# Projecting the 352 latent-attention columns as one group

## The diff under test

The 352 columns become one weight tile `mla_w` laid over slots 0 and 1 of the stream buffer. Its chunks 0 to 3 are loaded in the place of unit mla_a and chunks 4 to 7 in the place of unit mla_b; each load's own counting stays. The chunk loop multiplies all 352 columns at once, for the sample tiles into two jobs (mla.0 and mla.1, two tiles each, one tile to half a buffer), and then for the prompt tile into job mla.p. The separate pass over 96 columns is gone. The last job of both units is now mla.p.

```diff
-LAST_JOB[("in", "mla_a")], LAST_JOB[("in", "mla_b")] = "mla_a.p", "mla_b"
+LAST_JOB[("in", "mla_a")] = LAST_JOB[("in", "mla_b")] = "mla.p"
...
+        mla_w = carve(stream_r, 0, KD, MLA_IN)
...
+                if which in ("mla_a", "mla_b"):
+                    rows_ = slice(0, KD // 2) if which == "mla_a" else slice(KD // 2, KD)
+                    src = in_h[bass.ds(l, 1), :, rows_, MLA_AT:MLA_AT + MLA_IN]
+                    sp.dma_start(mla_w[:, rows_, :], src.rearrange("l p k n -> (l p) k n")).then_inc(s_unit[n % NSTREAM], 16)
+                    return
...
-                w = next_unit(l)
-                W.claim(pe, l, "mla_a.s")
-                o = bank(W, "mla_a.s")
+                next_unit(l)
+                for job in ("mla.0", "mla.1"):
+                    W.claim(pe, l, job)
                 for k in range(KD):
                     if k == 2:
                         W.taken(pe, l, f"{which}.w1")
+                    if k == KD // 2:
+                        next_unit(l)
                     if k >= 4:
                         T.taken(pe, l, f"{which}.{k}")
                     for t in range(TS):
-                        ins = mm(o[:, t * GW:(t + 1) * GW], hT[:, k, t * P:(t + 1) * P], w[:, k, 0:GW],
-                                 start=(k == 0 and t % 2 == 0), stop=(k == KD - 1 and t % 2 == 1))
+                        o = bank(W, f"mla.{t // 2}")[:, t % 2 * HALFW:t % 2 * HALFW + MLA_IN]
+                        ins = mm(o, hT[:, k, t * P:(t + 1) * P], mla_w[:, k, :], start=(k == 0), stop=(k == KD - 1))
+                        if k == KD - 1 and t % 2:
+                            W.finish(ins)
...
-                W.claim(pe, l, "mla_a.p")
+                W.claim(pe, l, "mla.p")
                 for k in range(KD):
-                    ins = mm(bank(W, "mla_a.p")[:, 0:GW], hT[:, k, SAMPLE:NTOK], w[:, k, 0:GW], start=(k == 0), stop=(k == KD - 1))
+                    ins = mm(bank(W, "mla.p")[:, 0:MLA_IN], hT[:, k, SAMPLE:NTOK], mla_w[:, k, :], start=(k == 0), stop=(k == KD - 1))
                 W.finish(ins)
...
-                        if arg == "mla":
-                            token_major(l, None, width=MLA_B, jobs=(("mla_b", range(NT)),))
```

More of the change, by code:

```diff
@@ L61 @@
 IN_AT = dict(u=0, vg=256, ca=512, cg=768, rq=1024, rk=1280, rv=1536, rgf=1792, rgb=2048, mla_a=2304, mla_b=2560)
-MLA_B = QL + KL + ROPE - GW
+MLA_AT = IN_AT["mla_a"]
 MOD_FIRST, MOD_UNITS = 8, 24
@@ L153 @@
     elif _k == "in":
-        W_JOBS += ["mla_a.s", "mla_a.p", "mla_b"] if _a == "mla" else [f"{_a}.s", f"{_a}.p"] if _a in TOKEN_MAJOR else [f"{_a}.0", f"{_a}.1"]
+        W_JOBS += ["mla.0", "mla.1", "mla.p"] if _a == "mla" else [f"{_a}.s", f"{_a}.p"] if _a in TOKEN_MAJOR else [f"{_a}.0", f"{_a}.1"]
         T_JOBS += ["ktok.0", "ktok.1", "ktok.p"] if _a == "rk" else []
@@ L226 @@
 LAST_JOB = {("in", g): (f"{g}.p" if g in TOKEN_MAJOR else f"{g}.1") for g in IN_AT}
-LAST_JOB[("in", "mla_a")], LAST_JOB[("in", "mla_b")] = "mla_a.p", "mla_b"
+LAST_JOB[("in", "mla_a")] = LAST_JOB[("in", "mla_b")] = "mla.p"
+assert UNITS.index(("in", "mla_a")) % NSTREAM == 0 and UNITS.index(("in", "mla_b")) % NSTREAM == 1
 LAST_JOB.update({("out", i): f"o.{TS - 1}" for i in range(NSTREAM)})
@@ L660, in load_unit @@
                     return
+                if which in ("mla_a", "mla_b"):
[3 more added lines that the diff above has]
+                    return
                 lo = IN_AT[which] if kind == "in" else which * GW
-                w = MLA_B if which == "mla_b" else GW
-                src = {"in": in_h, "out": out_h}[kind][bass.ds(l, 1), :, :, lo:lo + w]
-                sp.dma_start(stream[:, n % NSTREAM, :, 0:w], src.rearrange("l p k n -> (l p) k n")).then_inc(s_unit[n % NSTREAM], 16)
+                src = {"in": in_h, "out": out_h}[kind][bass.ds(l, 1), :, :, lo:lo + GW]
+                sp.dma_start(stream[:, n % NSTREAM], src.rearrange("l p k n -> (l p) k n")).then_inc(s_unit[n % NSTREAM], 16)
             def load_params(l):
@@ L906, in norm_into_mla @@
                         turn_prompt(l, which, k - 4)
-                W.finish(ins)
                 for k in (KD, KD + 1):
                     T.taken(pe, l, f"{which}.{k}")
-                W.claim(pe, l, "mla_a.p")
+                W.claim(pe, l, "mla.p")
                 for k in range(KD):
-                    ins = mm(bank(W, "mla_a.p")[:, 0:GW], hT[:, k, SAMPLE:NTOK], w[:, k, 0:GW], start=(k == 0), stop=(k == KD - 1))
+                    ins = mm(bank(W, "mla.p")[:, 0:MLA_IN], hT[:, k, SAMPLE:NTOK], mla_w[:, k, :], start=(k == 0), stop=(k == KD - 1))
                 W.finish(ins)
@@ L925, in feature_major, with token_major @@
                     W.finish(ins)
-            def token_major(l, g, width=GW, src=hT, jobs=None):
+            def token_major(l, g):
                 w = next_unit(l)
-                for job, tiles in (jobs or ((f"{g}.s", range(TS)), (f"{g}.p", [CTX]))):
+                for job, tiles in ((f"{g}.s", range(TS)), (f"{g}.p", [CTX])):
                     W.claim(pe, l, job)
@@ L933, in token_major @@
                         for k in range(KD):
-                            ins = mm(o[:, n * width:(n + 1) * width], src[:, k, t * P:(t + 1) * P], w[:, k, 0:width], start=(k == 0), stop=(k == KD - 1))
+                            ins = mm(o[:, n * GW:(n + 1) * GW], hT[:, k, t * P:(t + 1) * P], w[:, k, :], start=(k == 0), stop=(k == KD - 1))
                     W.finish(ins)
@@ L1569, in _ @@
                     elif kind == "in":
-                        if arg == "mla":
-                            token_major(l, None, width=MLA_B, jobs=(("mla_b", range(NT)),))
-                        elif arg in TOKEN_MAJOR:
+                        if arg in TOKEN_MAJOR:
                             token_major(l, arg)
-                        else:
+                        elif arg != "mla":
                             feature_major(l, arg)
@@ L1791, in _ @@
                         if arg == "mla":
-                            out(W, l, "mla_a.s", mla[:, 0:TS, 0:GW], bank(W, "mla_a.s").rearrange("p (t n) -> p t n", t=TS))
-                            out(W, l, "mla_a.p", mla[:, CTX, 0:GW], bank(W, "mla_a.p")[:, 0:GW])
-                            out(W, l, "mla_b", mla[:, :, GW:MLA_IN], bank(W, "mla_b")[:, 0:NT * MLA_B].rearrange("p (t n) -> p t n", t=NT))
+                            for i in range(2):
+                                out(W, l, f"mla.{i}", mla[:, 2 * i:2 * i + 2, :], bank(W, f"mla.{i}").rearrange("p (t n) -> p t n", t=2)[:, :, 0:MLA_IN])
+                            out(W, l, "mla.p", mla[:, CTX, :], bank(W, "mla.p")[:, 0:MLA_IN])
                         elif arg == "ca":
@@ L2107, in latents @@
             def latents(l):
-                W.taken(dve, l, "mla_a.p")
-                W.taken(dve, l, "mla_b")
+                W.taken(dve, l, "mla.1")
+                W.taken(dve, l, "mla.p")
                 link(V.tensor_tensor(lat_sq, mla[:, :, 0:QL + KL], mla[:, :, 0:QL + KL], ALU.mult))
@@ L2663, in _ @@
             with pool.Fori(0, DEPTH) as l:
-                W.wait(pool, l, "mla_a.s")
+                W.wait(pool, l, "mla.1")
                 settle(pool)
```

## The program it belongs to

```python
D_MODEL = 1024
MLA_Q_LORA, MLA_KV_LORA, MLA_ROPE = 192, 128, 32      # 352 columns
...
h = rms_norm(x, lw['norm1_g']) * (1 + sc1) + sh1
u, vg, ca, cg, rq, rk, rv, rgf, rgb, cq, ckv_raw, kpe = jnp.split(h @ lw['w_in'], splits, axis=-1)
...
y_d, ckv, kpe = latent_attention(cq, ckv_raw, kpe, ...)
```

## The kernel as it stood

| | |
|---|---|
| median of 3 runs | 2031.99 us (2027.08 to 2032.46) |
| span of the profiled execution | 2028.7 us |
| TensorE matmul busy | 1917.0 us (94%) |
| VectorE busy | 525.9 us (26%) |
| ScalarE busy | 407.4 us (20%) |
| shares of the chain that ended last | PE 60%, DMA 31%, DVE 4%, issue 2%, ACT 2% |

### Profiler output for the unedited kernel

The page is one execution under the profiler, slowest core; times in us unless marked ns, Lnnn a source line. Parts: engine busy times, 40 slices in busy tenths (PEclk is TensorE's granted clock), DMA queues, the critical chain, the costliest instruction groups (busy, mean ns, idle before and its releaser), DMA issues.

```text
span 2028.7 us, 35396 instructions
## 1 busy us (share of the span) xinstructions
PE 1917.0 (94%) x14938; PEld 1099.8 (54%) x14938; DVE 525.9 (26%) x1209; ACT 407.4 (20%) x917; POOL 160.2 (8%) x140
## 2 busy tenths in 40 slices
PE   5999999999999999999989999989999999999997
PEld 3756677894343434444465657778634444444442
DVE  1267123523010101111132932253411110101113
ACT  2231232223010101010132224232211010101012
POOL 0000001101011111111000000020000110101010
PEclk8999998998999999999999999999989999999998
DMA  8313122239989999999953122224698999999995
GB/s 318 104 52 116 42 84 86 107 156 374 358 349 389 406 391 405 390 403 394 409 195 128 43 92 74 83 66 198 239 358 304 397 397 399 396 401 397 401 403 206
DMA packets 119787, 533.18 MB, mean 263 GB/s; under 512 B 13328, under 2 KB 46224, under 8 KB 70288
## 3 DMA queue, kind: packets, MB, share of 16 engines
q1 hardware_dynamic: 104880, 503.89, 62.8%
q0 software_dynamic: 11712, 22.29, 5.0%
q10 hardware_dynamic: 3104, 5.67, 0.7%
HBM read 506.48 MB, written 25.33 MB: 262 GB/s over the span
## 4 chain that ended last, share of the span: by engine, by line
PE 60%; DMA 31%; DVE 4%; issue 2%; ACT 2%; SPq 1%; DVEq 0%; POOLq 0%; ACTq 0%
DMA ring<-w_up 28%; PE wide L1417 10%; PE wide L1404 9%; PE wide L924 9%; PE wide L934 8%; PE wide L1217 6%; PE turned L861 2%; DMA ring<-w_mod 2%; PE narrow L1449 2%; PE wide L901 2%; PE wide L1053 1%; PE narrow L826 1%; PE wide L1467 1%; PE narrow L1240 1%; DMA ring<-w_down 1%
## 5 line engine op out<-in xcount | busy, mean ns | idle before, releaser
L1404 PE MATMUL wide<-ring,ht 128*64 128x512 f32 x2048 | 457.7, 600 | 20.9 <-DMA ring<-w_up 18.3
L1404 PEld LDWEIGHTS wide<-ring,ht 128*64 128x64 f32 x2048 | 157.7, 138 | 313.9 <-issue 311.0
L1417 PE MATMUL wide<-ring,ht 128*32 128x256 f32 x3840 | 213.8, 380 | 0.0
L2472 DVE TENSOR_TENSOR ht<-ht,wide 128x512 f32<-128x512 f32 (+1 forms) x62 | 34.7, 559 | 650.2 <-ACT ht L1986 462.3
L924 PE MATMUL wide<-ht,stream 128*128 128x128 f32 (+1 forms) x640 | 176.9, 438 | 0.0
L1417 PEld LDWEIGHTS wide<-ring,ht 128*32 128x32 f32 x3840 | 122.0, 110 | 100.4 <-issue 23.4
L934 PE MATMUL wide<-stream,ht 128*128 128x256 f32 (+1 forms) x800 | 157.8, 359 | 0.0
L934 PEld LDWEIGHTS wide<-stream,ht 128*128 128x128 f32 x800 | 139.5, 191 | 16.7 <-issue 0.8
L1986 ACT ACTIVATE ht<-wide 128x512 f32<-128x512 f32 x32 | 19.1, 597 | 615.4 <-PE wide L1404 615.4
L924 PEld LDWEIGHTS wide<-ht,stream 128*128 128x128 f32 x640 | 97.6, 195 | 73.2 <-issue 73.2
L1449 PE MATMUL narrow<-ring,ht 128*64 128x512 f32 x576 | 128.0, 596 | 1.5 <-issue 1.5
(11 more groups left out here) (325 smaller groups left out, 1781.2 us busy)
## 6 DMA issues: line engine op xcount, KB each, us to landing
ring<-w_gate SPq DMA_DIRECT2D x128, 1024.0 KB, 12.2
ring<-w_up SPq DMA_DIRECT2D x128, 1024.0 KB, 14.5
ring<-w_down SPq DMA_DIRECT2D x72, 1024.0 KB, 24.4
x_xn_yt<-w_down SPq DMA_DIRECT2D x56, 1024.0 KB, 25.6
stream<-w_mod SPq DMA_DIRECT2D x38, 1024.0 KB, 5.3
stream<-w_in SPq DMA_DIRECT2D x20, 1024.0 KB, 7.1
ring<-w_mod SPq DMA_DIRECT2D x10, 1024.0 KB, 17.8
stream<-w_out SPq DMA_DIRECT2D x6, 1024.0 KB, 6.0
```

Of the source, the lines that this page charges most:

```text
L1404: ins = mm(psW[h * 64:(h + 1) * 64, 0, w * HALFW:(w + 1) * HALFW], xT[:, k, 0:CAPS], gate_up(k, w)[:, h * HALFW:(h + 1) * HALFW], start=(k ...
L1417: ins = mm(psW[q * STRIP:(q + 1) * STRIP, 1, w * QW:(w + 1) * QW], xT[:, k, CAPS:SLOTS], gate_up(k, w)[:, q * QW:(q + 1) * QW], start=(k = ...
```

## Expected

The prediction took TensorE to bound the kernel where the change acts; 2 x (5.0 us of stall - 2.45 us of saving) gave 5.1 us more, 2037 us, in 8 of 10 cases between 2031 and 2044 us.

## Measured

Run time went up by 0.54%.

The changed kernel takes 2041.52 us in the median of five runs (2039.30 to 2043.41), against 2031.99 us (2027.08 to 2032.98): the ratio is 1.0054, with a 95% interval of 1.0039 to 1.0069. On 2031.99 us that is 11.0 us more, between 7.9 and 14.0 us (the two medians lie 9.5 us apart). The profiled execution has a span of 2041.6 us.

The account below looks back on a forecast made before the run.

Parts of the forecast that it names:

- the direction: Whole kernel: 5.1 us more; chances 0.44 for slower by over 0.3%, 0.48 within 0.3%, 0.08 faster by over 0.3%.
- the saving: Latent projection: 40 joined 352-column matmuls at 0.593 us take 23.7 us a layer against 26.2 us, removing 2.45 us.
- the wait: Before the ca pass: its late load lands after 5.9 us, a new stall of about 5.0 us a layer.
- the bank claim: Start of the joined projection: claiming the second result bank earlier costs under 0.1 us.
- the clock: After the stall: sixteen records might again take 6.57, not 3.46 us; up to 3.1 us a layer, near 2043 us.

## Afterwards

### Why the prediction was right in direction and short in size

**The main cause.** The change makes ca's weights arrive too late. Both stream slots are now held until the last joined matmul, so the load of ca (the weights of the next projection, one small modulation unit further on) is issued 0.08 us after it and takes 5.15 us, with 1 us of other work to hide it. TensorE waits 4.3 us in each layer, and its ca pass then takes about 20.0 us instead of 17.5 us. With this late load put alone into the kernel before, nothing joined, it took 1.0061 times as long (1.0043 to 1.0078), within the noise as much as the change's 1.0054. With ca moved ahead of the modulation unit in the joined kernel, so that its load is hidden again, the loss was gone: 0.9987 (0.9967 to 1.0008). The move alone, in the kernel before, gave 1.0001.

**Right: the direction, though not as the likeliest of its outcomes.** The prediction said some 5.1 us slower, by the terms below. But it gave a loss of over 0.3% a chance of 0.44, less than the 0.48 for a time within 0.3%; measured was 0.54%.

**Right: the saving.** The prediction took 352 columns at the rate of the 256-column matmuls, 0.593 us; the trace shows 4.75 us for eight, 0.594 us. The saving of 2.45 us a layer is what that rate gives. The kernel's time alone does not show it: the joined kernel with ca moved ahead, which keeps the saving and has no wait, took 0.9987 times as long, in an interval that holds 1. The projection got shorter by more in these two traces (3.34 and 4.18 us), since its first sixteen records lost less to the half clock: 7.01 and 4.97 us, against 4.74 us at full clock, where the 256-column ones took 6.57 and 5.38 us against 3.46 us. The columns do not explain that part, and the joined kernel with ca moved ahead shows 7.48 and 6.66 us for the same sixteen records. That the 96-column matmuls were dear fits the weight loads, though no run here varied these: before, 80 of them ran back to back for 9.12 us beside 9.07 us of matmuls. The Trainium skill, "TensorE: Matmul & The Clock Gate", section "Back-to-back issue gap", says that the spacing of a stream of weight loads and matmuls is set by both. The trace agrees: a 96-column matmul took 0.2225 us, not the 0.162 us that 96 columns cost at the rate of the 256-column ones.

**Right: the wait, a little too long.** The prediction named the late load of ca and gave the new wait 5.0 us a layer, with 5.9 us to landing as two loads leave together. The trace shows 5.15 us on the chain and 4.27 and 4.35 us of growth: the second load, issued 0.48 us later, did not hold up the first by what had been added for it. One reading of the trace before was off, without entering the sum: the prediction has ca's load leave 8.9 us before its pass could begin, where the trace gives 9.8 us (63.38 to 73.19 us).

**Right: the bank claim.** The joined projection needs both result buffers at its start, so it had to wait for VectorE's eviction rather than ScalarE's. This was forecast at under 0.1 us; in the changed kernel the two ended at 41.47 and 41.38 us.

**Wrong: the clock left out of the likeliest sum.** The prediction took 2037 us as the likeliest and the fall of the clock as a mere possibility, up to 3.1 us a layer and 2043 us in all. The clock fell in both layers: granted 0.50, the 1.2 GHz level, over the first 5 us of the ca pass (74.60 to 79.60 us, and 1075 to 1080 us), after a wait in which TensorE ran one small unit; it cost 2.61 and 2.47 us. With four dummy matmuls in that wait the clock stayed at 1.00 and the pass at 17.57 us. The Trainium skill, "TensorE: Matmul & The Clock Gate", section "HAM oscillation — how this bites in real kernels", tells of the same thing, a wait for data between matmuls after which the next tile starts at the low clock; the trace agrees, with 0.50 behind 4.3 us of idling and 1.00 behind 1.0 us.

With the measured terms (4.3 us of wait, 2.55 us of clock, and a saving of 2.48 us, since the passes of one projection add up to 26.19 us before and 23.71 us after at full clock) the sum is 2 x (4.3 + 2.55 - 2.48) = 8.7 us, 2040.7 us. That is 2.3 us short of the 11.0 us, but inside the interval of 7.9 to 14.0 us more. The prediction's sum with the clock in it, 11.3 us more, comes nearer, but by luck: its wait and its clock were both too dear, by 0.7 and 0.55 us a layer. The same sums for the other kernels, 14.1 us more for the late load alone and 4.3 us more for the filled wait, lie inside theirs, 8.7 to 15.8 us and 3.0 to 9.5 us.

**Left open: whether the later stages lose as well.** The profile of the changed kernel shows 6.7 us more outside this stretch, most of it in retention and output passes at a lower clock. For the same 36 records of the output projection it has 11.05 and 11.02 us. The kernel before with the late load alone, which has the same wait, took 9.40 and 9.41 us. The kernel before with ca moved ahead, with neither the join nor the wait, took 9.45 and 9.41 us, and the joined kernel without the wait 8.01 and 9.46 us. These passes vary without following the wait, and the kernel before ranges from 2019.41 to 2036.24 us over 30 runs. What sets them was not tried; that a small part of the measured 11.0 us comes from there can't be ruled out.

### What to carry to other kernels

When a step is made to read several buffers to its end, look at which load each buffer's release starts, and at how much work lies between that release and the load's first use. Here 8.8 us of plain-looking narrow matmuls were the cover of a 5 us load; taking their columns into a pass that holds both buffers to its end uncovered it. Count the wait at its length plus what the clock takes after it (here 4.3 and 2.5 us a layer), and look for an order in which the freshly freed buffers are not the ones needed next.

### What the runs showed of the hardware

TensorE fell to half its clock after idling 4.3 us, and the pass of 17.5 us behind it paid 2.5 to 2.8 us, each of the four times this was traced. With four useless matmuls in the wait, which left 1.0 us of idling, the clock stayed at full speed and the pass took 17.57 us: idle time filled with useless work gave the next pass back its speed. At other places of the kernel the clock was less regular: the same 36 records of the output projection took between 8.01 us (granted 1.00) and 11.05 us (granted 0.72), and the first sixteen records of the joined projection between 4.97 us (granted 1.00) and 7.48 us (granted 0.66).
